# The recurrence of a delta-rule mixer: side products of TensorE behind merges and sums, side sums of VectorE in other slots, the state sums of both directions in one bank

### Which function is being tuned?

```python
def step(state, inp):                    # one token, for every head: state is 64 x 64
    r_t, w_t, k_t, v_t, a_t, b_t = inp
    sa = einsum('bhvk,bhk->bhv', state, a_t)
    state = state * w_t[:, :, None, :] + sa[..., None] * b_t[:, :, None, :] + v_t[..., None] * k_t[:, :, None, :]
    y = einsum('bhvk,bhk->bhv', state, r_t)
    return state, y
...
def direction(dirn):                     # forward and backward in time
    wl = w0[dirn] + tanh(xw @ w1[dirn]) @ w2[dirn]
    decay = exp(-exp(-softplus(-wl) - 0.5))
    a = sigmoid(a0[dirn] + (xa @ a1[dirn]) @ a2[dirn])
    kd = kf * (1.0 + (a - 1.0) * k_a)
    y = wkv7_scan(rf, decay, kd, vf, -kk, kk * a, reverse=(dirn == 1))
    bonus = sum(rf * kd * rkf, axis=-1, keepdims=True) * vf
    return y, bonus
y = y_f + y_b
yn = groupnorm(y) * lnx_w + lnx_b
out = (yn + bonus_f + bonus_b) * g       # g = sigmoid(xg @ g1) @ g2
```

### What does the change do?

TensorE's side jobs get new places, four to an iteration: after read_state(0) ("masks"), after read_state(1) ("last sum"), and right behind each merge ("merge 1", "merge 2"). c = 0 gets ss, bonus, sw0 and sa0; c = 1 gets nothing at the masks, two matmuls of sw1 at the last sum, its third at merge 1, and sa1 at merge 2; c = 2 gets the gate product in two halves at masks and last sum; c = 3 gets the two transposes there. The waits for bank 7 move to right ahead of the next user. The state sums of both directions go to bank 6 (`PP[0]`); they are issued direction by direction, and TensorE waits for its own last product of direction 0 (the new step S0) before it starts direction 1. On VectorE the scan is cut in two halves, `exclusive` moves from slot U6 to U5, `a_` and `r_` change order and slots, `rkk`, `y_bonus`, `keep_bonus`, `y_var` and `z_gate` change slots. On ScalarE `sigmoid` of sa, `factor`, `rstd`, `shifted_bonus` and `gate_weights` change places. No arithmetic is added or taken away.

```diff
-    both_x, both_p = (banks[:, 1024 * k:1024 * k + 1024].rearrange("p (h b) -> p h b", h=2) for k in (2, 3))
+    both_x = banks[:, 2048:3072].rearrange("p (h b) -> p h b", h=2)
+    state_sums = PP[0][:, P:2 * P].rearrange("p (d b) -> p d b", d=2)
...
+        def side(i, place):
+            j, c = i // TT, i % TT
+            bank, more = PP[1], j + 1 < KT
+            at_ = (c, place)
+            if at_ == (0, "masks") and more:
+                if j >= 2:
+                    od.wait(pe, j - 2, "y")
                 ss(j + 1, bank)
+            elif at_ == (0, "last sum") and more:
+                rd.wait(pe, j + 1, "mx")
                 bonus(j, bank)
...
+            elif at_ == (0, "merge 1") and more:
                 bd.wait(pe, j, "bon")
+                lora(j + 1, "sw0", bank)
+            elif at_ == (0, "merge 2") and more:
+                ra.wait(pe, j + 1, "sw0")
+                lora(j + 1, "sa0", bank)
+            elif at_ == (1, "last sum") and more:
+                ra.wait(pe, j + 1, "sa0")
+                lora(j + 1, "sw1", bank, 0)
+            elif at_ == (1, "merge 1") and more:
+                lora(j + 1, "sw1", bank, 1)
+            elif at_ == (1, "merge 2") and more:
+                ra.wait(pe, j + 1, "sw1")
+                lora(j + 1, "sa1", bank)
+            elif at_ == (2, "masks") and j >= 2:
...
+                gate(j - 2, bank, 0)
+            elif at_ == (2, "last sum") and j >= 2:
+                gate(j - 2, bank, 1)
+            elif at_ == (3, "masks") and j:
...
+                turn_y(j - 1, "bt", bank)
+            elif at_ == (3, "last sum") and j:
                 oa.wait(pe, j - 1, "zt")
+                turn_y(j - 1, "yt", bank)
...
-            for k in (() if last else (1, 0)):
-                for h in range(2):
-                    for d in range(2):
-                        g = d ^ q
-                        mm = pe.matmul(PP[d][hf(h), P:P + C], R.TK[it % 2][hf(g), d, P * k + C * h:P * k + C * h + C],
+            def state_sum(d):
+                g = d ^ q
+                for k in (1, 0):
+                    for h in range(2):
+                        mm = pe.matmul(PP[0][hf(h), P + C * d:P + C * d + C], R.TK[it % 2][hf(g), d, P * k + C * h:P * k + C * h + C],
                                        values(it, c, q, g, h) if k else R.SA[hf(g), h, :], start=k == 1, stop=k == 0)
+                return mm
+
             if not last:
-                pc.inc(mm, "S")
+                pc.inc(state_sum(0), "S0")
             for h in range(2):
+                if h and not last:
+                    pc.wait(pe, st, "S0")
+                    pc.inc(state_sum(1), "S")
                 for p in range(2):
                     mm = pe.matmul(PX[h][hf(p), C:2 * C], R.AM[it % 2][hf(p), h, q, 0:C], R.SA[hf(p), h, :],
                                    start=False, stop=True)
...
             elif at_ == (1, "U5") and more:
                 centre(j + 1, 0)
-            elif at_ == (1, "U6") and more:
                 exclusive(j + 1, 0)
...
             elif at_ == (2, "U5"):
+                if j >= 2:
+                    z_gate(j - 2, PP[1])
                 if more:
                     centre(j + 1, 1)
-                if j >= 2:
-                    z_gate(j - 2, PP[1])
-            elif at_ == (2, "U6") and more:
-                exclusive(j + 1, 1)
-            elif at_ == (3, "M") and more:
-                a_(j + 1, 0)
+                    exclusive(j + 1, 1)
+            elif at_ == (3, "M") and prev:
+                y_var(j - 1)
...
-            elif at_ == (3, "U5") and prev:
-                y_out(j - 1, PP[1])
+            elif at_ == (3, "U5"):
+                if more:
+                    a_(j + 1, 1)
+                if prev:
+                    y_out(j - 1, PP[1])
```

More of the change, by code:

```diff
@@ L638, in build @@
     PRE_PE = ["ss", "sw0", "sa0", "sw1", "sa1"]
-    PRE_ACT = ["ksq", "rn", "sw0", "sa0", "sw1", "sa1", "er0", "ea0", "ei0", "er1", "ea1", "ei1", "F"]
+    PRE_ACT = ["ksq", "rn", "sw0", "sa0", "sw1", "sa1", "er0", "ea0", "ei0", "er1", "ei1", "ea1", "F"]
     PRE_DVE = ["mx", "kkn", "G0", "G1", "AR0", "AR1"]
@@ L724, in bonus, with gate @@
             bp.inc(mm, "sum")
[L726 to L727 removed]
+        def gate(j, bank, part=None):
+            hi, lo = R.g2_high[j % 2], R.g2_low[j]
+            if part != 1:
+                pe.wait_ge(gate_low, 2)
+                pe.wait_ge(g2_high, j + 1)
+                pe.matmul(bank, hi[:, 0, :], R.ga_high, start=True, stop=False)
+                pe.matmul(bank, hi[:, 0, :], R.ga_low, start=False, stop=False)
+            if part == 0:
+                return
             pe.wait_ge(g2_low, j + 1)
[L729 to L731 removed]
             pe.matmul(bank, lo, R.ga_high, start=False, stop=False)
@@ L751, in aux @@
                 bonus(j, bank)
[L752 to L758, removed]
-                bd.wait(pe, j, "bon")
[L760 to L770, removed]
+            elif at_ == (0, "last sum"):
+                od.wait(pe, j - 2, "y")
+                bonus(j, bank)
+            elif at_ == (0, "merge 1") and more:
+                bd.wait(pe, j, "bon")
+                lora(j + 1, "sw0", bank)
[12 more added lines that the diff above has]
+                if more:
+                    ra.wait(pe, j + 1, "sa1")
+                else:
+                    bd.wait(pe, j, "bon")
+                gate(j - 2, bank, 0)
+            elif at_ == (2, "last sum") and j >= 2:
+                gate(j - 2, bank, 1)
+            elif at_ == (3, "masks") and j:
@@ L771, in aux_left @@
                 if j >= 2:
                     td.wait(pe, j - 2, "z")
-            elif slot == 6 and j:
+                else:
+                    ra.wait(pe, j + 1, "sa1")
+                turn_y(j - 1, "bt", bank)
+            elif at_ == (3, "last sum") and j:
                 oa.wait(pe, j - 1, "zt")
-            elif slot == 7 and j:
-                od.wait(pe, j - 1, "y")
+                turn_y(j - 1, "yt", bank)
         def scores(i):
@@ L966, in pe_rwkv @@
             if off:
-                aux(i, 0)
+                side(i, "masks")
                 square(i, 0, 1)
@@ L989, in pe_rwkv @@
             if off:
-                aux(i, 1)
+                side(i, "last sum")
                 merge(i, 1)
+                side(i, "merge 1")
                 for h in range(2):
                     grow(i, h, 5)
-                aux_gate(i)
             if seq:
@@ L1230, in act_rwkv @@
                     sigmoid(j + 1, "sw1", PP[1])
+                if c == 2 and more:
+                    factor(j + 1, "er0")
+                if c == 3 and more:
+                    factor(j + 1, "F")
             if seq:
@@ L1661, in dve_rwkv @@
             if off:
-                if c == 2:
-                    keep_bonus(j)
                 add_u(5)
```

100 lines of the change are left out of this document (46 added, 54 removed).

### What does the profiler show before the change?

The page is one execution under the profiler, slowest core; times in us unless marked ns, Lnnn a source line. Parts: engine busy times, 40 slices in busy tenths (PEclk is TensorE's granted clock), DMA queues, the critical chain, the costliest instruction groups (busy, mean ns, idle before and its releaser), DMA issues.

```text
span 2804.9 us, 55468 instructions
## 1 busy us (share of the span) xinstructions
PE 2689.7 (96%) x23340; PEld 2150.6 (77%) x23340; DVE 1408.2 (50%) x2497; ACT 1263.3 (45%) x2284; POOL 1244.1 (44%) x1148
## 2 busy tenths in 40 slices
PE   8999999989989999989999999899999999999999
PEld 6677888857777777777888877587777777788887
DVE  6847885055667777754888112702223333244410
ACT  5754443234566666544444225634444453422221
POOL 5234444545743434315444445054443644544443
PEclk9999999999999999999999999999999999999999
DMA  5112322322200000103323322032222322333322
GB/s 176 42 53 90 98 91 90 98 90 90 88 16 6 7 8 7 35 23 91 98 92 93 94 90 78 9 114 74 75 76 68 98 83 85 96 98 91 96 89 78
DMA packets 67079, 208.64 MB, mean 74 GB/s; under 512 B 14736, under 2 KB 15376, under 8 KB 66448
## 3 DMA queue, kind: packets, MB, share of 16 engines
q1 hardware_dynamic: 63680, 192.96, 22.4%
q0 software_dynamic: 2576, 10.78, 1.1%
q10 hardware_dynamic: 576, 1.35, 0.1%
HBM read 199.69 MB, written 4.19 MB: 73 GB/s over the span
## 4 chain that ended last, share of the span: by engine, by line
PE 86%; DVE 7%; ACT 3%; POOL 2%; issue 2%; DMA 0%; SPq 0%; DVEq 0%; ACTq 0%; POOLq 0%
PE banks L1765 22%; PE banks L1767 22%; PE banks L1766 22%; PE banks L807 6%; PE banks L816 1%; PE banks L1916 1%; POOL low L321 1%; ACT arena L1163 1%; PE banks L1978 1%; PE banks L873 1%; PE banks L1964 1%; DVE low L550 1%; PE banks L1953 1%; DVE arena L2779 1%; PE banks L1802 1%
## 5 line engine op out<-in xcount | busy, mean ns | idle before, releaser
L321 POOL TENSOR_TENSOR low<-arena,high 128x256 fp32r<-128x256 f32 (+3 forms) x820 | 968.5, 1205 | 1155.9 <-ACT high L309 1155.8
L1765 PE MATMUL banks<-high,high 128*128 128x512 f32 (+1 forms) x2736 | 1083.4, 396 | 9.7 <-DVE arena L2643 2.9
L1767 PE MATMUL banks<-high,low 128*128 128x512 f32 (+1 forms) x2736 | 1073.0, 392 | 0.0
L1766 PE MATMUL banks<-low,high 128*128 128x512 f32 (+1 forms) x2736 | 1072.8, 392 | 0.0
L309 ACT ACTIVATE high<-arena 128x1024 fp32r<-128x1024 f32 (+1 forms) x376 | 382.0, 1016 | 798.0 <-PE banks L1767 796.4
L1765 PEld LDWEIGHTS banks<-high,high 128*128 128x128 f32 x2736 | 514.6, 188 | 138.4 <-DVE arena L2643 5.0
L1767 PEld LDWEIGHTS banks<-high,low 128*128 128x128 f32 x2736 | 514.5, 188 | 119.8
L1766 PEld LDWEIGHTS banks<-low,high 128*128 128x128 f32 x2736 | 514.8, 188 | 118.1 <-issue 1.9
L2677 DVE TENSOR_TENSOR arena<-banks,arena 128x512 f32<-128x512 f32 x48 | 33.1, 692 | 424.5 <-PE banks L1767 423.4
L807 PE MATMUL banks<-arena 64*64 64x64 f32 x5632 | 207.0, 222 | 38.5 <-ACT arena L1163 31.5
L2808 DVE SCALAR_TENSOR_TENSOR arena<-arena 128x511 f32<-128x511 f32 x88 | 237.1, 2694 | 3.1
(11 more groups left out here) (313 smaller groups left out, 3076.8 us busy)
## 6 DMA issues: line engine op xcount, KB each, us to landing
arena<-weights SPq DMA_DIRECT2D x301, 512.0 KB, 3.5
arena<-weights SPq DMA_DIRECT2D x48, 448.0 KB, 3.2
arena<-weights SPq DMA_DIRECT2D x28, 256.0 KB, 2.6
arena<-tables POOLq DMA_DIRECT2D x5, 448.0 KB, 3.6
arena<-x_t SPq DMA_DIRECT2D x4, 512.0 KB, 5.8
x_spill<-arena POOLq DMA_DIRECT2D x1, 2048.0 KB, 9.3
arena<-x_spill POOLq DMA_DIRECT2D x1, 2048.0 KB, 8.9
out_t<-arena SPq DMA_DIRECT2D x8, 256.0 KB, 4.1
```

What stands on the lines that cost most here:

```text
L321: low = pool.tensor_tensor(lo[:, part], ring[w % RING][:, part], hi[:, part].bitcast(F32), ALU.subtract)
L1765: pe.matmul(dst, hi[:, c], x[0], start=kt == 0, stop=False)
L1766: pe.matmul(dst, hi[:, c], x[1], start=False, stop=False)
L1767: mm = pe.matmul(dst, lo[:, c], x[0], start=False, stop=kt == kts_of[t] - 1)
```

### How long did it take before?

| | |
|---|---|
| median of 3 runs | 2808.7 us (2799.99 to 2811.71) |
| the profiled execution | 2806.8 us, span 2804.9 us |
| mean granted clock of TensorE | 0.995 |
| TensorE busy | 2689.7 us, 96% of the span |
| VectorE, ScalarE, GpSimd busy | 1408.2, 1263.3, 1244.1 us |
| the recurrence | 768 to 1240 us of the span, 472 us |

### What was predicted before the run?

TensorE, busy 96% of the span, was taken as the bound, so edits count by its issue time and waits. Placements −13.1, state sums +20.2 and +1 gave +8.1 us, forecast 2815 us, range 2800 to 2828.

### What happened to the run time?

Change in run time: +0.19%.

| | before | after |
|---|---|---|
| median of 20 runs | 2808.12 us | 2812.61 us (2808.68 to 2815.99) |
| profiled execution, span | 2804.9 us | 2809.9 us |
| TensorE busy | 2689.7 us | 2706.7 us |

The ratio is 1.0019, 95% interval 1.0013 to 1.0025: the changed kernel is 0.19% slower, 3.7 to 7.0 us, clear of the measurement's noise and inside the 0.5% that the prediction takes as no change. The forecast was 2815 us, with a range of 2800 to 2828.

The account below looks back on a forecast made before the run.

Parts of the forecast that it names:

- the priced case: Whole kernel: the terms as summed, +2 to +14 us, own range 2810 to 2823 us; chance 0.50.
- rival 3: State sums: the wait costs its lower bound, +13 − 13.1 + 1, no change, 2802 to 2811 us; chance 0.20.
- State sums, +20.2: Sums in one bank with TensorE's wait S0: +0.36 us an advance, 56 times, +20.2 us.
- Behind the merges, −1.96 a group: TensorE behind four merges of each group with a successor: side products remove 0.49 us idle each, 1.96 us a group.
- Exclusive sum, −0.54 a group: VectorE at the masks of c = 2 and c = 3: moving the sum to U5 gains 0.15 and 0.39 us.
- +1 us for c = 3's slot U5: VectorE between U5 and U6 additions: moved work fills c = 3's whole room, may overrun 0.1 to 0.3 us; +1 in all.
- Gate halves: TensorE at c = 2: gate product, 1.13 us extra, becomes two places of 0.60 us, +0.07 us.
- rival 1: State chain becomes the bound: new_state starts on S, a late S stops read_state at 48 borders; +23 us, 2832; chance 0.18.
- Rival 2: Fills win: wait S0 nearly free and gains full, −10 us or beyond, 2795 to 2800 us; chance 0.12.

Follow-up runs that it names:

- the sums alone: Kernel before with only the state sums changed: one bank, direction by direction, wait S0; side products and VectorE's slots stay. 2833.09 us against 2808.23, ratio 1.0089.
- the wait covered: Changed kernel with direction 1's state sums behind all four output products: 2803.75 us against 2808.23 for the kernel before, ratio 0.9985.
- the order with the wait: Kernel before, both banks kept, state sums direction by direction with the wait S0: 2831.52 us against 2809.81, ratio 1.0081.
- the order alone: Kernel before, both banks kept, state sums direction by direction with first outputs between, without the wait: 2817.2 us against 2808.23, ratio 1.0032.
- the one fill taken back: Changed kernel with sa0 at the masks of c = 1 instead of merge 2 of c = 0: 2816.47 us against 2809.81 for the kernel before, 1.0026.
- the exclusive sum alone: Kernel before with only the exclusive sum moved from slot U6 to U5: 2803.43 us against 2808.23, ratio 0.9988.
- the three faster ones: Changed kernel with direction 1's sums behind all outputs, 2803.75 us; plus two more products behind merges, 2802.27; plus two banks where the second is free, 2793.83.

### Why was the prediction right?

The direction and the shape held: two large terms, of opposite sign, with the serial sums a little ahead. The difference itself was forecast too large: −13.1 + 20.2 + 1 = +8.1 us against +5.0 between the two profiled executions and +4.5 between the medians. In the two traces the recurrence with its tail is 5.5 us longer, and 6.8 without the 1.3 us that the kernel before lost in one stretch at 1.2 GHz (c = 2 of group 5, 16.89 us where the groups before have 15.57). The total alone doesn't tell the priced case from rival 3, whose range ends at 2811 us, 1.6 below the measured median; the experiments do. By terms:

- **State sums, +20.2.** Shown: the sums alone cost 22 to 25 us, 0.42 to 0.43 us an advance against 0.36. Bank, order and wait were told apart. Where the size was off: I let direction 0 start on free quarters, while its first records in fact stand among the grow products still running (922.25 to 922.54 for its eight records, 0.29 us against 0.21 in my sum); and direction 1 starts 0.29 us behind the start of direction 0's last record, against 0.27.
- **Behind the merges, −1.96 a group.** Shown by the waits, 31.5 to 17.6 us; the forecast was 18. I missed that grow 5 and 6 run faster when both copies are there, about 0.1 us at each filled merge. By the iterations of groups 2 to 6 the placements together (the changed kernel against the sums alone, mean of the five) give 61.72 − 59.41 = 2.31 us a group, against 1.99.
- **Exclusive sum, −0.54 a group.** In the changed kernel it came: from read_state's end to the squares c = 3 took 0.96 us and takes 0.52, so with two advances at 0.42 it should be 14.41 − 0.44 + 0.83 = 14.80 us, and measured are 14.81. But the working named only VectorE, and moved alone the sum gives 0.26 us a group, since ScalarE's shifted bonus takes back 0.3 of the 0.39. That this op also moved was in the diff; the step left out that the gain hangs on it.
- **+1 us for c = 3's slot U5.** Not there: the same arithmetic leaves nothing for it.
- **Gate halves.** 0.69 and 0.70 us rather than 0.60 each: one waits for the sigmoid of sa1, the other for additions behind the slow half scan. The forecast of c = 2, 14.5, was 0.3 too low, 0.2 of it for these and 0.1 for the two advances. Neither wait was in my list: I didn't follow the queue of ScalarE's outputs and the sigmoid, nor what GpSimd does while the scan runs. The halves of the scan were said to cost nothing.
- **State chain (rival 1).** Its first step came: new_state starts on S. Its second didn't: read_state did not wait for the state in the changed kernel. Rival 2 would have needed a cheap wait, and fell. Rival 3 (+13 us for the sums, the wait free) is near what the run without the wait shows, +9, but the change has the wait.

Both large terms were too small, and that they cancel is luck: the sums by 56 × 0.06 = 3 us, the placements by 4 (about −16 by the iterations, against −13.1 + 1). The medians give the placements −20.5 us, and the two profiled executions −23.1. Of those, 4.7 us lie ahead of the recurrence, which the change doesn't touch: there the profile of the sums alone spent 20.5 us at 1.2 GHz and that of the changed kernel 10.2. Another 2 are such stretches inside the recurrence. Whether the medians hold the same share of clock isn't settled.

What was not tried: one bank on four quarters without an order between the directions. The halves of the array that serve the two directions would then write the same bank and partitions at the same time; no run shows what comes of that.

### What carries over to other kernels?

Moving work under a wait is worth the wait (0.49 us here) and little more (0.1), so first ask what the move needs: here a free bank, paid by serial state sums with a wait of TensorE for itself, at 0.42 us in 56 places. Look for the cheapest order of such a wait (independent products between it and what it waits for) and use the costly form only where the resource is really taken; both, with two more products behind merges and some 4 us of clock, turned +0.2% into −0.5%. And where an op moves out of the way of a wait, ask which engine is late next, and by how much: ScalarE took back 0.3 of 0.4 us here until its own op moved too. The same goes for an op that starts at a new moment: look at what GpSimd runs then.

### What did the runs show of the hardware?

TensorE waiting for its own semaphore starts the next product 0.29 us behind the start of the last record that it waits for; that record is 0.22 us long, so the hand-over is about 0.07, little more than the 0.05 that the prediction read between two engines. That 0.05 is not the same everywhere. TensorE starts 0.05 us behind the end of the copy in all 64 starts of grow behind L1163, where it has that one wait. It starts 0.15 us behind the end of X in all seven starts of `solve` that wait for it (in i = 3 of the kernel before 825.40 and 825.55), where X is the second of two waits in its list. No run changed the order of two waits, so whether that is the reason is open.

A half scan of VectorE and a product of GpSimd, both on SBUF, held each other up: whichever started second took longer. The scan took 1.76 us in place of 0.68 where it started 0.09 us behind (four groups of the changed kernel), and the product 1.74 in place of 1.27 to 1.30 where the scan was 0.01 us ahead (the same four groups with the wait covered).

The end of the recurrence, where few products are left, differs in clock from kernel to kernel. A stretch of the changed kernel there (granted clock 0.50, that is the 1.2 GHz level):

```profile
1244.80:1255.00 10.20, 9.46 (x92) 7.15 (x93) 2.28 (x7) 1.64 (x6) 0.83 (x2) 0.50 0.19 57
```

and in the one with the wait covered, in the same place:

```profile
1240.00:1250.00 10.00, 8.99 (x106) 6.96 (x107) 4.85 (x11) 1.64 (x6) 0.87 (x2) 1.00 0.32 107
```

The last iteration, up to the first product of the layer's output projection, takes 26.6 us in the one and 22.7 in the other. Over the kernels it goes with the length of that stretch: 26.0 us before, and 27.0 in the sums alone and in the order with the wait, all with 10.2 us at 1.2 GHz as in the changed kernel; 25.2 and 25.6 in the order alone and the one fill taken back, with 6.8; 23.8 in the exclusive sum alone, with 3.4; and 22.2 to 22.7 in the three faster ones, with none. So some 4 us of what those gained is clock for the most part. At this place it doesn't touch the comparison of before and after. Ahead of the low clock TensorE is busy 2.69 of 3.80 us in the changed kernel; with the wait covered it is busy 3.71 of 5.00 in the like place, and the clock stays up. No run shows what decides.
